# Delta rule: late keys on ScalarE, another order on VectorE, outputs turned in two steps, substitution cut elsewhere

## Chip, cores and metric

The kernel runs on one core of a Trainium2 chip. The metric is device time of one execution in microseconds (us); lower is better. TensorE (PE) multiplies and transposes, VectorE (DVE) and ScalarE (ACT) work on what it leaves in PSUM, GpSimd (POOL) does small work in SBUF, and SyncE (SP) asks for the transfers. Each engine runs its own list of instructions in order; semaphores are the only link between the lists.

## The reference, cut to what matters

Two transformer-like layers in float32, 512 tokens of width 1024. The change touches the first layer's gated delta rule (8 heads, keys and values of 128) and what surrounds it: the gate projection `z` before it and the output projection `w_out` behind it.

```python
def gdn_chunked(q, k, v, g, beta):
    ...
    lmat = jnp.where(strict, a_in, 0.0) + jnp.eye(CHUNK, dtype=a_in.dtype)
    sol = lax.linalg.triangular_solve(lmat, rhs, left_side=True, lower=True, unit_diagonal=True)
    u, w = sol[..., :dv], sol[..., dv:]
    ...
    def step(state, xs):
        u_i, w_i, qk_i, q_i, k_i, gl = xs
        v_new = u_i - jnp.einsum("bhcd,bhde->bhce", w_i, state)
        o = jnp.einsum("bhcd,bhde->bhce", q_i, state) + jnp.einsum("bhij,bhje->bhie", qk_i, v_new)
        state = state * gl[..., None, None] + jnp.einsum("bhcd,bhce->bhde", k_i, v_new)
        return state, o
...
o_a = gdn_chunked(q, k, v, g, beta)
o_a = rms_norm(o_a, gdn_norm_w) * jax.nn.silu(z_a.reshape(bsz, s, GDN_HEADS, GDN_DV).astype(f32))
...
mix = jnp.concatenate([o_a, o_s], axis=-1) @ w_out
```

## The kernel before, in words

Every large product is computed in three matmuls of a rounded format: each operand is split into a high part (ScalarE copies it, `split` L1418 for weights, `act_split` L1426 for activations) and a low part (VectorE subtracts, L2090 and L2099), and TensorE adds high by high, high by low and low by high (L657 to L659). So each block of weights passes through ScalarE, then VectorE, then TensorE; `w_high`, `w_low` and `w_used` count it. Four blocks lie in `w_raw`, two in split form. One block of the gate projection is 24 matmuls of 512 columns.

The gate projection has 16 blocks, `gated(0)` to `gated(15)` on each engine (L888, L1634, L2377). On ScalarE and VectorE `gated(i)` splits the weights of block i + 2; on ScalarE it also applies silu to block i (L1641 and L1646, counted in `z_silu`). `gated(14)` and `gated(15)` split the first two blocks of `w_out`. The blocks of the gate are spread between the parts of the delta rule, so that TensorE has work while the others prepare the next part. Blocks 8 to 15 are the delta rule's own gate; block i goes to bank i % 2.

**The substitution.** Triangular blocks of 32 rows are inverted on VectorE alone: 31 steps of two instructions (`eliminate`, L2393 and L2396), cut into five parts that stand between the splits of `gated(1)` to `gated(5)`. Two transposes (L2413, L2416) hand the inverses to TensorE, whose `merge_in_32` waits for the first.

**The walk.** Four chunks c of 128 tokens, each in two halves q of four heads. TensorE per chunk: `turn_kv` (keys and values to token order, L966 and L968), `k_state` (L976), `q_state` (L985), `solve` (L996), half a gate block, `outputs` (L1007 for the state, L1010 for the output), the other half block. ScalarE: `scaled_v` (L1713, the turned values scaled into `VS`), `faded_q` (L1722), `o_squares` (L1729). VectorE, in this order from the second chunk on: `late_k` (L2449, the turned keys scaled into `KB`, which `outputs` reads; none in the last chunk), `less_state` (L2456, subtracts the state's part; `solve` waits for it), `o_normed` of the chunk before (L2498 and L2499), `solved` (L2465), `stated` (L2475 and L2481, new state and output sum), `gated(11 + c)`, `o_sum` (L2489 to L2491, sums of squares; GpSimd raises them to a power, L3002). `less_state` waits for `d_vs` from `scaled_v` and for `d_ks` from `k_state`.

**Behind the walk.** TensorE runs `gated(15)`, then `o_turn` of all chunks (L1022, 32 transposes, waits for `d_normed`), then the first block of rows of `w_out` (`row_block`, L698 to L700, four tiles in the order 1, 2, 3, 0). Before each tile it waits for VectorE's `o_gated` (L2506, output times gate, eight instructions), counted in `d_gated`. On VectorE the list there is: split of `gated(14)`, `o_sum`, split of `gated(15)`, `o_normed`, `o_gated`.

## Time and profile before

| | us |
|---|---|
| median of 3 runs (1625.51 to 1627.35) | 1627.12 |
| the profiled execution's own time | 1626.75 |
| its span | 1624.9 |
| TensorE busy | 1586.6 (98%) |
| VectorE busy | 931.4 (57%) |
| ScalarE busy | 671.5 (41%) |
| GpSimd busy | 170.3 (10%) |

The time of a run is the span and 1.85 us around it. A busy TensorE row is modelled (matmuls overlap), so idle time on it is read from the starts of its instructions. The granted clock is at its full level (2.4 GHz) in all 40 slices of the page.

### The profile page before, as it was taken

Reading aid. Unit: us, or ns where it says so; the run is one execution under the profiler, and the core shown is the slowest. Engines: PE = TensorE matmul, PEld = TensorE weight load, DVE = VectorE, ACT = ScalarE, POOL = GpSimd, SP = SyncE. Lnnn points to the kernel's source line nnn. Section 1 sums busy time; section 2 is a strip of 40 time slices with the busy share of each in tenths; the row PEclk is TensorE's granted clock in tenths of the full one; section 3 lists DMA queues with packets and bytes.
Section 4 is the critical chain, followed back from the end, with each engine's and each line's share of the span. In section 5 each row is a group of like instructions: output and inputs, shape, how many; then the busy total and the mean of one; then the engine's idle time right before and its main releaser. Section 6 shows DMA issues by size and latency. Waiting matters only on the chain.

```text
span 1624.9 us, 21269 instructions
## 1 busy us (share of the span) xinstructions
PE 1586.6 (98%) x8221; PEld 1306.4 (80%) x8221; DVE 931.4 (57%) x1390; ACT 671.5 (41%) x1159; POOL 170.3 (10%) x191
## 2 busy tenths in 40 slices
PE   7999999999999999999999999999999999999998
PEld 6877878788787877788888788778778888888886
DVE  5678858856636677766434547555556533333334
ACT  5464456554334333344323454444444422232321
POOL 2011215510001000000000133311000000000000
PEclk9999999999999999999999999999999999999999
DMA  6354224220164886632323133122224233323232
GB/s 197 91 118 121 74 78 104 78 67 27 63 222 136 292 270 225 208 113 84 120 91 129 34 102 85 54 71 65 65 78 130 65 103 90 103 91 103 91 101 67
DMA packets 195400, 179.08 MB, mean 110 GB/s; under 512 B 5982, under 2 KB 175021, under 8 KB 192244
## 3 DMA queue, kind: packets, MB, share of 16 engines
q1 hardware_dynamic: 191888, 169.56, 34.2%
q10 hardware_dynamic: 2276, 6.95, 1.3%
q0 software_dynamic: 1152, 1.44, 0.5%
q8 instruction: 55, 0.90, 0.2%
q14 instruction: 29, 0.24, 0.0%
HBM read 173.58 MB, written 4.58 MB: 110 GB/s over the span
## 4 chain that ended last, share of the span: by engine, by line
PE 90%; DVE 5%; ACT 2%; DMA 2%; issue 1%; POOL 0%; SPq 0%; DVEq 0%; ACTq 0%; POOLq 0%
PE acc L657 17%; PE acc L658 16%; PE acc L659 16%; PE acc L698 7%; PE acc L700 7%; PE acc L699 7%; PE acc L1195 2%; PE acc L1197 2%; PE acc L713 2%; PE acc L711 2%; PE acc L712 2%; PE acc L1196 2%; DMA early<-decay_rows 1%; PE acc L1339 1%; DVE w_low L2090 1%
## 5 line engine op out<-in xcount | busy, mean ns | idle before, releaser
L2090 DVE TENSOR_TENSOR w_low<-w_raw,w_high 128x1024 fp32r<-128x1024 f32 x230 | 285.0, 1240 | 529.8 <-ACT w_high L1418 529.4
L1418 ACT ACTIVATE w_high<-w_raw 128x1024 fp32r<-128x1024 f32 x224 | 237.3, 1059 | 633.8 <-PE acc L659 380.4
L657 PE MATMUL acc<-h_high,w_high 128*128 128x512 f32 (+1 forms) x1248 | 487.7, 391 | 8.3 <-DVE w_low L2090 2.8
L659 PE MATMUL acc<-h_high,w_low 128*128 128x512 f32 (+1 forms) x1248 | 480.1, 385 | 0.0
L658 PE MATMUL acc<-h_low,w_high 128*128 128x512 f32 (+1 forms) x1248 | 479.9, 385 | 0.0
L657 PEld LDWEIGHTS acc<-h_high,w_high 128*128 128x128 f32 x1248 | 235.3, 189 | 68.4 <-issue 17.9
L659 PEld LDWEIGHTS acc<-h_high,w_low 128*128 128x128 f32 x1248 | 235.1, 188 | 46.9
L658 PEld LDWEIGHTS acc<-h_low,w_high 128*128 128x128 f32 x1248 | 235.3, 189 | 45.3 <-issue 1.2
L698 PE MATMUL acc<-w_high,act_high 128*128 128x512 f32 x496 | 193.4, 390 | 2.8 <-DVE arena L2810 1.5
L700 PE MATMUL acc<-w_high,act_low 128*128 128x512 f32 x496 | 193.0, 389 | 0.0
L699 PE MATMUL acc<-w_low,act_high 128*128 128x512 f32 x496 | 193.0, 389 | 0.0
L698 PEld LDWEIGHTS acc<-w_high,act_high 128*128 128x128 f32 x496 | 93.1, 188 | 23.1 <-DVE arena L2810 1.9
L700 PEld LDWEIGHTS acc<-w_high,act_low 128*128 128x128 f32 x496 | 93.1, 188 | 19.3
L699 PEld LDWEIGHTS acc<-w_low,act_high 128*128 128x128 f32 x496 | 93.1, 188 | 19.2
L2208 DVE SCALAR_TENSOR_TENSOR arena<-acc,conv_params,arena 128x511 f32<-128x511 f32 (+2 forms) x108 | 80.6, 746 | 2.5
L2595 DVE SCALAR_TENSOR_TENSOR arena<-acc,params,arena 128x511 f32<-128x511 f32 x88 | 65.6, 746 | 1.5
L2099 DVE TENSOR_TENSOR act_low<-arena,act_high 128x512 fp32r<-128x512 f32 x78 | 53.0, 685 | 16.8 <-ACT act_high L1426 16.8
L1426 ACT ACTIVATE act_high<-arena 128x512 fp32r<-128x512 f32 x78 | 47.9, 620 | 28.4 <-PE acc L700 21.1
L2894 POOL TENSOR_SCALAR small<-small 128x1 f32<-128x1 f32 x17 | 4.0, 234 | 382.6 <-ACT arena L1442 382.6
L1969 ACT ACTIVATE arena<-acc,small 128x512 f32<-128x512 f32 x32 | 21.7, 684 | 50.7 <-DVE small L2763 50.7
L1195 PE MATMUL acc<-w_high,h_high 128*128 128x512 f32 x96 | 37.7, 392 | 1.6 <-DVE h_low L2145 1.0
L711 PE MATMUL acc<-h_high,act_high 128*128 128x512 f32 x96 | 37.5, 391 | 0.0
(388 smaller groups left out, 1942.5 us busy)
## 6 DMA issues: line engine op xcount, KB each, us to landing
w_raw<-w_in SPq DMA_DIRECT2D x68, 512.0 KB, 3.9
w_raw<-w_mlp SPq DMA_DIRECT2D x64, 512.0 KB, 3.8
w_raw<-w_up SPq DMA_DIRECT2D x44, 512.0 KB, 4.0
arena<-w_ada SPq DMA_DIRECT2D x13, 1024.0 KB, 8.0
w_raw<-w_out SPq DMA_DIRECT2D x24, 512.0 KB, 3.3
early<-w_ada SPq DMA_DIRECT2D x11, 1024.0 KB, 6.5
w_raw<-w_down SPq DMA_DIRECT2D x22, 512.0 KB, 3.3
w_raw<-w_branch_gate SPq DMA_DIRECT2D x16, 512.0 KB, 3.9
```

What stands on the lines that cost most here:

```text
L657: pe.matmul(out_, wh, xh, start=start, stop=False)
L658: pe.matmul(out_, wh, xl, start=False, stop=False)
L659: return pe.matmul(out_, wl, xh, start=False, stop=stop)
L698: pe.matmul(o, AH[:, r, tc], WH[:, s, fc], start=k_is_0, stop=False)
L699: pe.matmul(o, AH[:, r, tc], WL[:, s, fc], start=False, stop=False)
L700: m = pe.matmul(o, AL[:, r, tc], WH[:, s, fc], start=False, stop=False)
L711: pe.matmul(o, AH[:, r, tc], wh[:, i, fc], start=False, stop=False)
L1195: pe.matmul(o, xh, WH[:, n % 2, wc], start=k == 0, stop=False)
L1418: f(WH[:, off % 2, :], RAW[:, off % 4, :], ACT.Copy).then_inc(sem("w_high"), 1)
L2090: tt(WL[:, off % 2, :], RAW[:, off % 4, :], WH[:, off % 2, :].bitcast(F32), ALU.subtract).then_inc(sem("w_low"), 1)
L2208: stt(tap(n)[:, lag:T], PS[:, conv_bank(n), 0:T - lag], CW[:, at:at + 1], tap(n)[:, lag:T], ALU.mult, ALU.add).then_inc(sem("conv_step"), 1)
L2595: stt(o, PS[:, ffn_bank(q, j), 0:T - lag], w, o, ALU.mult, ALU.add).then_inc(sem("ffn_step"), 1)
```

## The change

1. `late_k` leaves VectorE (two instructions of 128x512 per chunk) and becomes eight instructions of 128x128 per chunk on ScalarE, right behind `scaled_v`.
2. VectorE's list per chunk is written in another order: `less_state` first, then `solved`, then `o_sum` and (behind `stated`) `o_normed` of the chunk before, then the split.
3. Behind the walk VectorE runs `o_sum`, split 14, `o_normed`, all eight `o_gated`, and only then split 15. ScalarE applies silu to block 15 before it splits weights for `gated(15)`. TensorE turns the outputs of chunks 0 to 2 between the two halves of `gated(15)` and those of chunk 3 behind it; `o_gated` and the waits of `row_block` follow that order (first halves of chunks 0 to 2, second halves, then chunk 3).
4. The substitution's parts are cut after 8, 5, 5, 6 and 7 steps and no longer after 7, 6, 6, 6 and 6.

```diff
@@ TensorE
-            def o_turn(c):
-                pe.wait_ge(sem("d_o"), 2 * NT)
+            def o_turn(c, q):
                 if c == NT - 1:
-                    pe.wait_ge(sem("z_silu"), 16)
-                for q in range(2):
-                    pe.wait_ge(sem("d_normed"), 2 * c + q + 1)
-                    for h in range(4 * q, 4 * q + 4):
-                        m = pe.transpose(PS[:, (2 * c + 2) % 8 + q, (h % 4) * P:(h % 4 + 1) * P], GQ[:, 8 * c + h, :],
-                                         IDN)
-                    m.then_inc(sem("d_o_turned"), 1)
+                    pe.wait_ge(sem("z_silu"), 15 + q)
+                else:
+                    pe.wait_ge(sem("d_o"), 2 * NT)
+                pe.wait_ge(sem("d_normed"), 2 * c + q + 1)
+                for h in range(4 * q, 4 * q + 4):
+                    m = pe.transpose(PS[:, (2 * c + 2) % 8 + q, (h % 4) * P:(h % 4 + 1) * P], GQ[:, 8 * c + h, :], IDN)
+                m.then_inc(sem("d_o_turned"), 1)
...
-            gated(15)
-            for c in range(NT):
-                o_turn(c)
-            row_block(0, WO_N, 0, WO_A, True, lambda t: pe.wait_ge(sem("d_gated"), 2 * ((t + 3) % 4) + 2),
+            gated(15, [0])
+            for q in range(2):
+                for c in range(NT - 1):
+                    o_turn(c, q)
+            gated(15, [1])
+            for q in range(2):
+                o_turn(NT - 1, q)
+            row_block(0, WO_N, 0, WO_A, True, lambda t: pe.wait_ge(sem("d_gated"), (t + 3) % 4 + 4 + (t == 0)),
                       tiles=[1, 2, 3, 0], used_by=0)
@@ ScalarE
+            def late_k(c, q):
+                if c:
+                    act.wait_ge(sem("d_out"), 2 * c - 1 + q)
+                for h in range(4 * q, 4 * q + 4):
+                    m = f(KB[:, h, :], PS[:, 2 + 3 * q, (h % 4) * P:(h % 4 + 1) * P], ACT.Copy, scale=kds[:, c, h:h + 1])
+                m.then_inc(sem("d_kd"), 1)
...
             for q in range(2):
                 scaled_v(0, q)
+            for q in range(2):
+                late_k(0, q)
...
-                if c == NT - 1:
+                if c < NT - 1:
+                    for q in range(2):
+                        late_k(c, q)
+                else:
                     act.wait_ge(sem("d_qs"), 2 * NT - 2)
...
-            gated(15)
+            used(0, Z_N + 15)
+            f(z_gate(7), PS[:, 1, :], ACT.Silu).then_inc(sem("z_silu"), 1)
+            split(0, Z_N + 17)
@@ VectorE
-            eliminate(31, 24)
+            eliminate(31, 23)
             gated(2)
-            eliminate(24, 18)
+            eliminate(23, 18)
             gated(3)
-            eliminate(18, 12)
+            eliminate(18, 13)
             gated(4)
-            eliminate(12, 6)
+            eliminate(13, 7)
             gated(5)
-            eliminate(6, 0)
+            eliminate(7, 0)
...
-            def late_k(c, q):
-                dve.wait_ge(sem("d_turned"), 2 * c + q + 1)
-                if c:
-                    dve.wait_ge(sem("d_out"), 2 * c - 1 + q)
-                tt(KB[:, 4 * q:4 * q + 4, :], bank(2 + 3 * q), heads(kds, c, q), ALU.mult).then_inc(sem("d_kd"), 1)
...
-                dve.wait_ge(sem("d_o_turned"), 2 * c + q + 1)
+                dve.wait_ge(sem("d_o_turned"), 3 * q + c + 1 if c < NT - 1 else 7 + q)
                 dve.wait_ge(sem("z_silu"), 12 + 4 * q)
...
-            for q in range(2):
-                late_k(0, q)
...
-            for q in range(2):
-                o_sum(0, q)
             gated(11)
             mixed = arena(16 * T, 16, T)
             for c in range(1, NT):
-                if c < NT - 1:
-                    for q in range(2):
-                        late_k(c, q)
                 for q in range(2):
                     less_state(c, q)
                 for q in range(2):
-                    o_normed(c - 1, q)
+                    solved(c, q)
                 for q in range(2):
-                    solved(c, q)
+                    o_sum(c - 1, q)
                 if c == NT - 1:
                     for j in range(2):
                         act_split(0, j, WO_A, mixed)
                 for q in range(2):
                     stated(c, q)
-                gated(11 + c)
                 for q in range(2):
-                    o_sum(c, q)
-            gated(15)
+                    o_normed(c - 1, q)
+                if c < NT - 1:
+                    gated(11 + c)
+            for q in range(2):
+                o_sum(NT - 1, q)
+            gated(14)
             for q in range(2):
                 o_normed(NT - 1, q)
-            for c in range(NT):
-                for q in range(2):
-                    o_gated(c, q)
+            for c in range(NT - 1):
+                o_gated(c, 0)
+            for c in range(NT - 1):
+                o_gated(c, 1)
+            for q in range(2):
+                o_gated(NT - 1, q)
+            gated(15)
```

Where instructions now stand, at the three places that the prediction speaks of. Rows of the changed kernel carry its own line numbers; the names are the functions of the section above.

VectorE, third chunk (c = 2), before. In order: split of `gated(12)`, `o_sum` of chunk 1 (the second half left out), `late_k`, `less_state`, `o_normed` of chunk 1 (second half left out), `solved`.

```order
L2090 TENSOR_TENSOR w_low<-w_raw,w_high 128x1024
L2489 TENSOR_REDUCE small<-arena 128x4
L2490 TENSOR_TENSOR small<-small 128x4
L2491 TENSOR_SCALAR small<-small 128x4
...
L2449 TENSOR_TENSOR early<-acc,small 128x512 x2
L2456 SCALAR_TENSOR_TENSOR early<-acc,small,early 128x128 x8
L2498 TENSOR_TENSOR small<-small 128x4
L2499 TENSOR_TENSOR arena<-arena,small 128x512
...
L2465 TENSOR_TENSOR early<-acc,small 128x512 x2
```

VectorE at the same place, changed: split (L2108), `less_state` (L2467), `solved` (L2476), `o_sum` (L2500 to L2502), `stated` (L2486, L2492), `o_normed` (L2509, L2510); the second halves of the last three are left out.

```order
L2108 TENSOR_TENSOR w_low<-w_raw,w_high 128x1024
L2467 SCALAR_TENSOR_TENSOR early<-acc,small,early 128x128 x8
L2476 TENSOR_TENSOR early<-acc,small 128x512 x2
L2500 TENSOR_REDUCE small<-arena 128x4
L2501 TENSOR_TENSOR small<-small 128x4
L2502 TENSOR_SCALAR small<-small 128x4
...
L2486 SCALAR_TENSOR_TENSOR early<-early,small,acc 128x128 x4
L2492 TENSOR_TENSOR arena<-arena,acc 128x512
...
L2509 TENSOR_TENSOR small<-small 128x4
L2510 TENSOR_TENSOR arena<-arena,small 128x512
```

Between the split and `less_state` stood `o_sum` and `late_k`; now nothing stands there, and `o_normed` has moved behind `stated`.

VectorE behind the walk, before: split of `gated(15)`, `o_normed` of the last chunk (second half left out), `o_gated`, the next activation splits.

```order
L2090 TENSOR_TENSOR w_low<-w_raw,w_high 128x1024
L2498 TENSOR_TENSOR small<-small 128x4
L2499 TENSOR_TENSOR arena<-arena,small 128x512
...
L2506 SCALAR_TENSOR_TENSOR arena<-acc,params,arena 128x4x128 x8
L2099 TENSOR_TENSOR act_low<-arena,act_high 128x512 x2
```

The same place, changed: the first split is that of `gated(14)`, the second, behind `o_gated` (L2517), that of `gated(15)`.

```order
L2108 TENSOR_TENSOR w_low<-w_raw,w_high 128x1024
L2509 TENSOR_TENSOR small<-small 128x4
L2510 TENSOR_TENSOR arena<-arena,small 128x512
...
L2517 SCALAR_TENSOR_TENSOR arena<-acc,params,arena 128x4x128 x8
L2108 TENSOR_TENSOR w_low<-w_raw,w_high 128x1024
L2117 TENSOR_TENSOR act_low<-arena,act_high 128x512 x2
```

One split that stood ahead of `o_normed` and `o_gated` now stands behind both.

ScalarE, from the split of `gated(12)` to the end of the third chunk, before: split, silu, `scaled_v`, `faded_q`, `o_squares`.

```order
L1418 ACTIVATE w_high<-w_raw 128x1024
L1646 ACTIVATE arena<-acc 128x512
L1713 ACTIVATE early<-acc,small 128x128 x8
L1722 ACTIVATE arena<-acc,small 128x128 x8
L1729 ACTIVATE arena<-arena 128x512 x2
```

Changed, with `scaled_v` at L1716 and the new `late_k` at L1725.

```order
L1421 ACTIVATE w_high<-w_raw 128x1024
L1649 ACTIVATE arena<-acc 128x512
L1716 ACTIVATE early<-acc,small 128x128 x8
L1725 ACTIVATE early<-acc,small 128x128 x8
L1733 ACTIVATE arena<-acc,small 128x128 x8
L1740 ACTIVATE arena<-arena 128x512 x2
```

Eight instructions are added between `scaled_v` and `faded_q`; the same stands in the first two chunks, and nothing is added in the last.

## Rows read from the trace of the kernel before

**Rows 1.** The page: busy time by engine; the chain that ended last, by engine.

```profile
PE 1586.6 (98%) x8221; PEld 1306.4 (80%) x8221; DVE 931.4 (57%) x1390; ACT 671.5 (41%) x1159; POOL 170.3 (10%) x191
...
PE 90%; DVE 5%; ACT 2%; DMA 2%; issue 1%; POOL 0%; SPq 0%; DVEq 0%; ACTq 0%; POOLq 0%
```

**Rows 2.** TensorE's waits, 285 to 435 us: total us, times, longest.

```profile
PE acc L996 <- DVE early L2456: 1.9, 2, 1.4
PE acc L657 <- DVE w_low L2090: 1.7, 2, 1.3
...
PE acc L1022 <- DVE arena L2499: 0.7, 1, 0.7
```

**Rows 3.** Stretches: chunks 1, 2, 3, then behind; length, busy by engine, clock.

```profile
370.26:386.44 16.18, 16.18 (x121) 15.14 (x120) 11.43 (x30) 7.04 (x20) 1.89 (x2) 1.00 0.10 33
386.44:404.40 17.96, 16.59 (x121) 15.29 (x120) 12.61 (x33) 7.04 (x20) 2.00 (x2) 1.00 0.09 31
404.40:419.64 15.24, 14.32 (x98) 12.83 (x96) 10.45 (x25) 7.88 (x22) 2.00 (x2) 1.00 0.11 36
419.64:430.72 11.08, 9.51 (x57) 7.87 (x56) 7.29 (x15) 4.33 (x7) 2.00 (x2) 1.00 0.28 94
```

**Rows 4.** Timeline of TensorE: start, length, line, tile, count, [idle before, releaser].

```profile
375.58 1.95 PE L996 MATMUL acc<-early,arena 128*128 128x128 f32 x16
...
393.29 2.19 PE L996 MATMUL acc<-early,arena 128*128 128x128 f32 x16 [1.37 <-DVE early L2456]
...
407.56 2.19 PE L985 MATMUL acc<-early,arena 128*128 128x128 f32 x16 [0.34 <-ACT early L1713]
410.33 2.19 PE L996 MATMUL acc<-early,arena 128*128 128x128 f32 x16 [0.58 <-DVE early L2456]
...
425.08 2.78 PE L1022 MATMUL acc<-masks,arena 128*128 128x128 f32 x24
...
430.72 0.47 PE L698 MATMUL acc<-w_high,act_high 128*128 128x512 f32 x1 [0.75 <-DVE arena L2506]
```

**Rows 5.** Timeline of VectorE in the walk and behind it.

```profile
387.79 1.22 DVE L2090 TENSOR_TENSOR w_low<-w_raw,w_high 128x1024 fp32r<-128x1024 f32 x1 [2.03 <-ACT w_high L1418]
...
390.91 1.29 DVE L2449 TENSOR_TENSOR early<-acc,small 128x512 f32<-128x512 f32 x2
392.12 2.15 DVE L2456 SCALAR_TENSOR_TENSOR early<-acc,small,early 128x128 f32<-128x128 f32 x8
...
426.43 1.23 DVE L2090 TENSOR_TENSOR w_low<-w_raw,w_high 128x1024 fp32r<-128x1024 f32 x1 [2.23 <-ACT w_high L1418]
...
429.17 5.35 DVE L2506 SCALAR_TENSOR_TENSOR arena<-acc,params,arena 128x512 f32<-128x512 f32 x8
```

**Rows 6.** Timeline of ScalarE in the walk and behind it.

```profile
388.14 2.17 ACT L1713 ACTIVATE early<-acc,small 128x128 f32<-128x128 f32 x8
...
404.94 1.06 ACT L1418 ACTIVATE w_high<-w_raw 128x1024 fp32r<-128x1024 f32 x1 [0.55 <-PE acc L659]
...
426.31 0.58 ACT L1646 ACTIVATE arena<-acc 128x512 f32<-128x512 f32 x1
```

**Rows 7.** Timelines of VectorE, then GpSimd, in the substitution.

```profile
298.49 1.23 DVE L2090 TENSOR_TENSOR w_low<-w_raw,w_high 128x1024 fp32r<-128x1024 f32 x1
299.63 0.36 DVE L2393 TENSOR_TENSOR acc<-acc,early 128x192 f32<-128x192 f32 x1
...
304.74 2.01 DVE L2090 TENSOR_TENSOR w_low<-w_raw,w_high 128x1024 fp32r<-128x1024 f32 x1
...
322.94 2.11 DVE L2413 STREAM_TRANSPOSE arena<-early 128x1024 f32<-128x1024 f32 x1
...
297.70 5.45 POOL L2982 TENSOR_TENSOR small<-small 128x32 f32<-128x32 f32 x1
```

**Rows 8.** Waits without a releaser over the whole span, TensorE and ScalarE.

```profile
PE acc L657 <- issue: 2.2, 1, 2.2
...
ACT act_high L1426 <- issue: 2.0, 1, 2.0
```

## The prediction

> **What bounds the kernel now.** I read the page first, then TensorE's waits in the part of the program that the change touches, then that part cut into stretches, then the three engines' timelines. TensorE is busy 98% of the span and carries 90% of the chain that ended last [rows 1], so only time in which TensorE stands still, or is given other work, can change the end; what another engine gains counts only where TensorE waits for it. The change leaves TensorE's matmuls and transposes as they are. Its waits here are few [rows 2]: 1.9 us for `less_state`, 1.7 us for low halves of gate weights during the substitution, 0.7 us for `o_normed`, and, seen on single instructions, 0.34 us for `scaled_v` and 0.75 us for `o_gated` [rows 4]. Listed idle time is less than what is lost, since an instruction behind a gap also runs longer (2.19 against 1.95 us). The stretches show the loss whole [rows 3]: chunk 2 has the same 121 TensorE instructions as chunk 1 and takes 17.96 against 16.18 us. A sum of such losses is the most that the change can win: chunk 2, chunk 3, the part behind the walk, and the substitution. The granted clock is 1.00 in all four stretches, so nothing here is a matter of clock.
>
> **Chunk 2: 1.78 us.** In chunk 1 `solve` starts 375.58 - 370.26 = 5.32 us into the chunk without a wait, in chunk 2 it starts 6.85 us in, at 393.29 [rows 3, 4]. The cause is VectorE's list: its split ends at 387.79 + 1.22 = 389.01, then come 1.9 us of `o_sum` and from 390.91 `late_k`, and `less_state` starts only at 392.12 [rows 5]. In the new order nothing stands in between. `scaled_v` starts at 388.14 and is done in two halves of 1.08 us, at 389.22 and 390.31 [rows 6]; `less_state` needs 2.15 us for both halves, so they are done at about 390.3 and 391.4. TensorE wants them at 386.44 + 5.32 = 391.76 and 0.9 us later: 1.4 and 1.2 us to spare. The whole loss of 17.96 - 16.18 = 1.78 us goes.
>
> What was in the way lies elsewhere now. `o_sum` and `solved` fall into VectorE's wait for TensorE (it was busy 12.61 of 17.96 us, and loses `late_k`). `o_normed`, two halves, 1.5 us (from 426.43 + 1.23 = 427.66 to 429.17 [rows 5]), stands ahead of the split, where VectorE idled 2.03 us for ScalarE's high half [rows 5]; if that cover were gone, the 1.2 us ahead of `solve` still stand behind it. `late_k` costs ScalarE eight instructions of the form of `scaled_v`, 2.17 us against 1.29 us on VectorE [rows 5, 6]. It starts at 390.31 and ends at 392.5; `outputs`, which reads its result, begins 9.9 us into the chunk, at 396.3, and `faded_q` after that. ScalarE is busy 7.04 us of a chunk [rows 3], so 2.17 more fit. In chunk 0 it pushes the split behind it by half a microsecond; that weight is multiplied 14 us later. All this costs nothing.
>
> **Chunk 3: 1.3 of 1.72 us.** Chunk 3 is chunk 1 without eight transposes of keys (0.87 us: 24 take 2.78 us, the last of them overlapping what follows [rows 4]) and without the state's eight matmuls (1.79 us, estimated from the eight of `solve`, 1.95 us with such an overlap): 16.18 - 2.66 = 13.52 us, against 15.24 [rows 3]. The 1.72 us are lost ahead of `q_state` and `solve` [rows 4]. The chunk now starts at 386.44 + 16.18 = 402.62. In chunk 2 `scaled_v` starts 388.14 - 386.44 = 1.70 us into the chunk; so 404.32 here, halves done at 405.40 and 406.49. `q_state`, which overwrites what `scaled_v` reads, wants them at 402.62 + 0.87 + 1.79 = 405.28 and 0.9 us later, 406.18; with 0.1 us for the signal the second half starts at 406.59, 0.41 us late. `less_state` follows at 406.5 and 407.6, wanted from 407.5 and 408.4: no wait. So 0.41 us of the loss stays, 1.3 go.
>
> In this I took ScalarE's split to begin 0.26 us into the chunk: in chunk 2 it fits with silu, 1.06 and 0.58 us with a little overlap, into the 1.70 us ahead of `scaled_v`. In chunk 3 it began at 404.94, 0.54 us after 404.40 [rows 6], with no cause that the rows name. If these 0.28 us stay, the gain is 1.0.
>
> **Behind the walk: 1.1 of 2.14 us.** Before, the stretch takes 11.08 us [rows 3] for 24 gate matmuls (425.08 - 419.64 = 5.44) and 32 transposes (about 3.5): 8.94, so 2.14 are lost, to `o_normed` behind the split of `gated(15)` and then to `o_gated`. Now it starts at 402.62 + 13.52 + 0.41 = 416.55. Half of `gated(15)` ends at 419.3, 24 transposes at 422.0, the other half at 424.8. VectorE: `outputs` of chunk 3 ends at 413.7, `faded_q` (as `scaled_v`, from its first half on) at 415.3, `stated` at 416.1, then `o_normed` of chunk 2 to 417.6 (wanted at 419.3), `o_sum` to 419.5, split to 420.7, `o_normed` of chunk 3 to 422.2, three `o_gated` of 5.35 / 8 = 0.67 us [rows 5] to 424.2.
>
> The fourth `o_gated` reads the gate's second half, and that is the new bound: silu of block 15 cannot start before the block ends at 424.8. With about 0.26 us for the signal (425.08 to silu at 426.31, less the split ahead of it) and 0.58 us for silu [rows 6] it is done at 425.64; the fourth `o_gated` then takes until about 426.35. Before, two `o_gated` from 429.17 let `row_block` start at 430.72, 0.19 us after the second's time, so now 426.55. The stretch takes 10.0 us and gains 1.1. Tile 0's last `o_gated` ends at about 429.0, wanted at 426.55 + 18 matmuls = 430.6. Split 15, now behind `o_gated`, is done by 430.3; TensorE wants it after 24 matmuls, at 432.0. Nothing is queued behind it that is late: the activation splits have a full block's 5.44 us.
>
> **Substitution: nothing.** Its 31 steps and the splits between them run on VectorE without a gap up to the transpose at 322.94 (none of the rows there carries an idle time [rows 7]), and `merge_in_32` waits for that transpose. The new cuts only move splits: the first by one step, about 0.8 us (two instructions such as the one of 0.36 us), from 298.49 to 299.3, so that `gated(4)` waits; the second stays at 304.74, since as many steps and splits precede it; the third and fourth come 0.8 to 0.9 us earlier, which takes most of the 1.7 us [rows 2] that `gated(5)` and `gated(7)` wait. But TensorE then waits for 322.94 + 2.11 = 325.05 as before. What it does not lose earlier it loses there: 0. The bounds are a gain of 1.7 us (if VectorE were not the chain) and a loss of 0.8.
>
> A rule could speak against the moved split. At 298.49 it took its usual 1.23 us, although GpSimd ran one instruction from 297.70 to 303.15 [rows 7]; so I price the overlap at 0. The Trainium skill ("SBUF — State Buffer", section "Who interferes with whom") says that VectorE, in an instruction with two inputs in SBUF, and GpSimd share one pair of ports under an exclusive lock, and that the later one waits for the whole instruction of the other. By that rule a split at 299.3 would end 3.9 us later and the sum would be -0.3 us; by the row it is -4.2.
>
> **Sum.** 1.78 + 1.3 + 1.1 + 0 = 4.2 us. The profiled execution took 1626.75 us, so its like would take 1622.6; the median of the runs is 0.37 us higher, and from it I forecast 1627.12 - 4.2 = 1622.9. All that follows the walk moves forward as a block: the rows show no wait of TensorE there that ends by a fixed time.
>
> **Rivals.**
> - *The tail is not won.* If VectorE reaches its fourth `o_gated` over 1.4 us later than I have it, its list and not silu bounds the tail; For it: GpSimd's powers stand between `o_sum` and `o_normed`, and VectorE was busy 7.29 of 11.08 us there [rows 3]. Against it: 1.4 us of slack. Won is then 3.1 us: 1624.0.
> - *The substitution gives too.* If the earlier splits of its later parts also free the end of the chain, up to 1.7 us come on top: 1621.2. Against it: the transpose at 322.94 has all 31 steps ahead of it.
> - *GpSimd blocks the moved split.* The instruction from 297.70 to 303.15 holds the split at 299.3 until it ends, 3.9 us, and the steps, the transpose and `merge_in_32` with it: 4.2 - 3.9 = 0.3 us remain, 1626.8. The row of 298.49 speaks against it. (It is the skill's rule above.)
> - *It ends slower: stalls of issue.* ScalarE's list becomes 24 instructions longer and VectorE's six shorter, so all that follows, in all loops up to the end, stands elsewhere in their streams. Waits without a releaser exist: 2.2 us on TensorE, 2.0 us on ScalarE [rows 8]. One new one of 2.1 us on the path leaves 2.1 us of gain, 1625.0; from the second on the change has won nothing, and three give 4.2 - 6.3 = -2.1, so 1629.2. Against it: in the whole span there is hardly one of this size per engine.
>
> **How the numbers follow.** Forecast (3.6 to 4.8 us won): 0.62. Tail not won, or one stall: 0.18. Substitution gives too: 0.07. Moved split blocked, or the gain lost in another way: 0.08. Slower: 0.05. A measurement of this kernel can tell 0.2%, 3.25 us, from no change; so faster means below 1623.9. Faster is the forecast, the third case and a third of the second: 0.62 + 0.07 + 0.06 = 0.75. Within 0.2%: the rest of the second and the fourth: 0.20. Slower: 0.05. The range takes the forecast's bounds and the second and third case nearly whole: 1621.4 to 1624.8.
>
> **What would show it.** Right: chunk 2 takes 16.2 us from `turn_kv` to `turn_kv`, with no wait ahead of `solve`; chunk 3 takes about 13.9, with a short wait of `q_state` for `scaled_v`; from the start of `gated(15)` to `row_block` 10.0 us, with `row_block` waiting for `o_gated` and `o_gated` for silu; `gated(4)` waits for its low half and `merge_in_32` still starts at about 325.2. Wrong: a wait of `outputs` for `late_k`, of `solve` for `less_state`, of the last transposes for `o_normed`, or a later `merge_in_32`.

## The result, and the profile after

| | before | after |
|---|---|---|
| median of five runs (range) | 1627.12 (1625.51 to 1628.72) | 1619.31 (1618.98 to 1621.91) |
| the profiled execution's own time | 1626.75 | 1620.31 |
| its span | 1624.9 | 1618.5 |

The ratio is 0.9962 (95% interval 0.9951 to 0.9973): 0.4% faster. The forecast was 1622.9 with a range of 1621.4 to 1624.8; the median lies below the range. What has to be explained is therefore not whether the change won its 4.2 us, but where another 3.6 us came from.

The page of the kernel after: busy time by engine and the chain by engine, to hold against [rows 1].

```profile
PE 1584.5 (98%) x8221; PEld 1303.5 (81%) x8221; DVE 928.1 (57%) x1384; ACT 677.4 (42%) x1183; POOL 171.3 (11%) x191
...
PE 90%; DVE 4%; DMA 2%; ACT 2%; issue 1%; SPq 0%; POOL 0%; DVEq 0%; ACTq 0%
```

TensorE has the same 8221 instructions and still bounds the kernel. VectorE has lost six instructions, ScalarE has gained 24.

The same stretches as in [rows 3], kernel after: chunks 1, 2 and 3, then the tail from `gated(15)` to `row_block` (length, busy time by engine, granted clock, DMA share, GB/s).

```profile
367.97:384.15 16.18, 16.18 (x121) 15.14 (x120) 10.80 (x29) 9.11 (x28) 1.99 (x2) 1.00 0.11 33
384.15:400.32 16.17, 16.17 (x121) 15.14 (x120) 11.70 (x32) 9.10 (x28) 2.00 (x2) 1.00 0.11 34
400.32:414.32 14.00, 13.94 (x98) 12.68 (x96) 10.51 (x26) 7.88 (x22) 2.37 (x2) 1.00 0.11 39
414.32:424.21 9.89, 9.35 (x58) 7.84 (x56) 8.58 (x19) 3.35 (x6) 2.91 (x2) 1.00 0.15 53
```

Against [rows 3] the stretches gain 0, 1.79, 1.24 and 1.19 us: 60.46 - 56.24 = 4.22 us. TensorE's waits from 285 to 435 us, kernel after, answer to [rows 2]:

```profile
PE acc L657 <- DVE w_low L2108: 1.1, 2, 0.5
PE acc L916 <- DVE arena L2431: 0.5, 1, 0.5
...
PE acc L698 <- DVE arena L2517: 0.3, 1, 0.3
PE acc L1022 <- ACT arena L1768: 0.2, 1, 0.2
```

No wait of `solve` for `less_state` and none for `o_normed` is left. The rows of TensorE that answer to [rows 4]:

```profile
373.29 1.95 PE L996 MATMUL acc<-early,arena 128*128 128x128 f32 x16
...
389.47 1.95 PE L996 MATMUL acc<-early,arena 128*128 128x128 f32 x16
...
403.21 2.19 PE L985 MATMUL acc<-early,arena 128*128 128x128 f32 x16
405.23 1.95 PE L996 MATMUL acc<-early,arena 128*128 128x128 f32 x16
...
417.04 2.78 PE L1022 MATMUL acc<-masks,arena 128*128 128x128 f32 x24
...
423.26 0.66 PE L1022 MATMUL acc<-masks,arena 128*128 128x128 f32 x4 [0.25 <-ACT arena L1768]
424.21 0.47 PE L698 MATMUL acc<-w_high,act_high 128*128 128x512 f32 x1 [0.29 <-DVE arena L2517]
```

`solve` starts 5.32 us into both chunk 1 and chunk 2. In chunk 3 only `q_state` (403.21) comes late. At the end the last four transposes wait for silu of block 15 and `row_block` for the fourth `o_gated`. VectorE, to hold against [rows 5]:

```profile
385.50 1.23 DVE L2108 TENSOR_TENSOR w_low<-w_raw,w_high 128x1024 fp32r<-128x1024 f32 x1 [0.42 <-ACT w_high L1421]
387.06 2.16 DVE L2467 SCALAR_TENSOR_TENSOR early<-acc,small,early 128x128 f32<-128x128 f32 x8 [0.34 <-ACT early L1716]
...
420.28 2.06 DVE L2517 SCALAR_TENSOR_TENSOR arena<-acc,params,arena 128x512 f32<-128x512 f32 x3
423.31 3.38 DVE L2517 SCALAR_TENSOR_TENSOR arena<-acc,params,arena 128x512 f32<-128x512 f32 x5 [0.97 <-ACT arena L1768]
```

`less_state` now follows the split and waits only for `scaled_v`. Three `o_gated` are done at 422.34, and VectorE then stands 0.97 us until silu has finished. ScalarE, to hold against [rows 6]:

```profile
385.86 2.16 ACT L1716 ACTIVATE early<-acc,small 128x128 f32<-128x128 f32 x8
387.85 2.23 ACT L1725 ACTIVATE early<-acc,small 128x128 f32<-128x128 f32 x8
...
400.58 1.06 ACT L1421 ACTIVATE w_high<-w_raw 128x1024 fp32r<-128x1024 f32 x1 [0.27 <-PE acc L659]
...
422.61 0.60 ACT L1768 ACTIVATE arena<-acc 128x512 f32<-128x512 f32 x1 [6.49 <-PE acc L659]
```

`late_k` ends at 390.08; `outputs` of that chunk starts at 394.01.

**The rest lies ahead of the change.** `gated(3)`, the block during which the first moved split runs, starts on TensorE at 294.40 us before and at 292.35 after: 2.05 of the 6.44 us between the two profiled executions exist before any changed instruction matters. The granted clock is part of this. A slice of the page is 41 us long and shows 90% or more in all 40 slices of both kernels; stretches of 5 us show more. Two of them in the kernel before, the first in front of the change and the second far behind it:

```profile
125.00:130.00 5.00, 4.90 (x26) 4.39 (x25) 4.93 (x7) 2.00 (x4) 0.57 (x1) 0.66 0.54 166
...
1265.00:1270.00 5.00, 3.99 (x21) 4.02 (x22) 4.20 (x8) 3.42 (x9) 0.88 (x2) 0.66 0.29 105
```

The same two places in the kernel after:

```profile
125.00:130.00 5.00, 4.90 (x32) 4.14 (x29) 4.93 (x7) 1.76 (x4) 1.95 (x2) 1.00 1.03 138
...
1260.00:1265.00 5.00, 5.00 (x32) 5.00 (x31) 4.18 (x11) 3.70 (x9) 0.24 (x1) 0.66 0.21 74
```

At the second place both executions ran part of the 5 us at the lower of the two clock levels (1.2 GHz), at the first only the one before did. TensorE at the first place, where L842 and L807 are transposes far ahead of the change, before:

```profile
124.63 1.09 PE L842 MATMUL acc<-masks,arena 128*128 128x128 f32 x8 [1.63 <-DVE arena L2262]
125.83 1.61 PE L807 MATMUL acc<-masks,arena 128*128 128x128 f32 x8
...
129.74 0.39 PE L657 MATMUL acc<-h_high,w_high 128*128 128x512 f32 x1
```

And after:

```profile
124.24 1.09 PE L842 MATMUL acc<-masks,arena 128*128 128x128 f32 x8 [1.40 <-DVE arena L2280]
125.44 1.09 PE L807 MATMUL acc<-masks,arena 128*128 128x128 f32 x8
...
127.73 0.39 PE L657 MATMUL acc<-h_high,w_high 128*128 128x512 f32 x1
```

The same eight transposes take 1.61 against 1.09 us, and a distance of 0.39 us between the two executions at L842 has grown to 2.01 us by the second L657. So 1.62 us here are clock; the 0.39 us stood there before the clock fell, and nothing here explains them. The profiles divide the 6.44 us into 2.05 ahead of the change, 0.21 in the substitution (`gated(3)` to `merge_in_32`: 30.85 and 30.64 us), 4.22 in the walk and behind it; the remaining -0.04 lies elsewhere. (The kernel after had one more low stretch, at 516 us; it cost nothing, as the last section shows.)

### The profile page after: what moved, and what is told of

It reads as the page before. It is cut to its first block, busy times and chain, and to the rows that moved or that the text cites. A ratio compares the mean times of both kernels' runs of the same rounds, so it can differ in the third digit from the quotient of the medians.

```text
span 1618.5 us, 21287 instructions
## 1 busy us (share of the span) xinstructions
PE 1584.5 (98%) x8221; PEld 1303.5 (81%) x8221; DVE 928.1 (57%) x1384; ACT 677.4 (42%) x1183; POOL 171.3 (11%) x191
## 4 chain that ended last, share of the span: by engine, by line
PE 90%; DVE 4%; DMA 2%; ACT 2%; issue 1%; SPq 0%; POOL 0%; DVEq 0%; ACTq 0%
PE acc L657 16%; PE acc L658 16%; PE acc L659 16%; PE acc L698 7%; PE acc L700 7%; PE acc L699 7%; PE acc L1198 2%; PE acc L1200 2%; PE acc L1199 2%; PE acc L713 2%; PE acc L711 2%; PE acc L712 2%; DMA early<-decay_rows 1%; PE acc L1342 1%; PE acc L1326 1%
## 5 line engine op out<-in xcount | busy, mean ns | idle before, releaser
L2108 DVE TENSOR_TENSOR w_low<-w_raw,w_high 128x1024 fp32r<-128x1024 f32 x230 | 284.4, 1237 | 529.8 <-ACT w_high L1421 529.4
L657 PE MATMUL acc<-h_high,w_high 128*128 128x512 f32 (+1 forms) x1248 | 487.9, 391 | 5.9 <-issue 2.2
L657 PEld LDWEIGHTS acc<-h_high,w_high 128*128 128x128 f32 x1248 | 234.9, 188 | 66.2 <-issue 16.8
```

Of the source, the lines that this page charges most:

```text
L657: pe.matmul(out_, wh, xh, start=start, stop=False)
L2108: tt(WL[:, off % 2, :], RAW[:, off % 4, :], WH[:, off % 2, :].bitcast(F32), ALU.subtract).then_inc(sem("w_low"), 1)
```

## Experiments

Two theories for the missing 3.6 us: *chance*, the granted clock differs from execution to execution and the five executions of the kernel before happened to get less of it, as those after got more; or *the change*, which would have to be worth 6 us or more somewhere. And three mechanisms of the prediction: the order on VectorE wins the chunks; silu of block 15 bounds the tail; the cuts give nothing.

The table holds all runs: stages from TensorE's starts in each profile, medians and ratios against the kernel before on the same chip. "Tail" is `gated(15)` to `row_block`.

| | chunk 1 | chunk 2 | chunk 3 | tail | sum | median (runs) | ratio |
|---|---|---|---|---|---|---|---|
| before | 16.18 | 17.96 | 15.24 | 11.08 | 60.46 | | |
| before_again | 16.18 | 17.94 | 15.25 | 11.09 | 60.46 | 1624.62 (11) | 0.9994 [0.9985, 1.0003] |
| after_again | 16.18 | 16.17 | 14.00 | 9.89 | 56.23 | 1621.36 (9) | 0.9974 [0.9964, 0.9984] |
| after_beside | 16.18 | 16.17 | 14.00 | 9.89 | 56.24 | 1622.01 (11) | 0.9979 [0.9970, 0.9988] |
| walk_only | 16.18 | 16.17 | 14.00 | 11.09 | 57.43 | 1622.24 (12) | 0.9985 [0.9976, 0.9993] |
| tail_only | 16.18 | 17.94 | 15.22 | 9.89 | 59.23 | 1623.42 (10) | 0.9994 [0.9985, 1.0003] |
| cuts_only | 16.18 | 17.93 | 15.24 | 11.09 | 60.44 | 1624.09 (11) | 0.9996 [0.9988, 1.0005] |
| late_k_on_vector | 16.18 | 16.17 | 14.24 | 9.89 | 56.47 | 1621.24 (10) | 0.9977 [0.9968, 0.9986] |
| scalar_late_k_old_order | 16.75 | 16.74 | 14.98 | 9.89 | 58.35 | 1623.24 (10) | 0.9988 [0.9979, 0.9998] |
| silu_late | 16.18 | 16.17 | 14.00 | 10.90 | 57.24 | 1621.51 (1) | |
| block15_whole | 16.18 | 16.17 | 14.00 | 8.85 | 55.20 | 1620.48 (6) | 0.9970 [0.9958, 0.9982] |
| block15_again | 16.18 | 16.17 | 14.00 | 8.85 | 55.20 | 1620.19 (5) | 0.9965 [0.9951, 0.9979] |

A stage repeats to 0.03 us where the edit does not touch it; the medians of one and the same kernel move by some tenths up to 2.7 us (1619.31, 1621.36 and 1622.01 for the kernel after). So mechanisms are judged by the stages.

**Both kernels again: before_again, after_again, after_beside.** No edit.

> The kernel before, unchanged, to see how much its own executions differ. Two theories on the 2.0 us that the profile of the changed kernel gained ahead of the first changed instruction (TensorE ran at its lower clock level for 3.4 us from 126.2 us on in the profile before, and not in that of after). Theory 'chance': the place and number of such stretches differ from execution to execution of one kernel, so this profile shows them at other places than 126 us, and its executions spread over 2 to 3 us. Theory 'tied to the kernel': the stretch from 126 us on is there again, at the same place, and the time is 1627 us with little spread. Both: ratio 1.000.

> The changed kernel, unchanged. Theory 'chance': the stretches of lower clock lie elsewhere than at 516 and 1260 us, the median comes nearer to what the changed stretches gained by the trace (chunk 2 1.8, chunk 3 1.3, behind the walk 1.2, substitution 0.2: 4.5 us, ratio 0.9972) than the 6.2 us of the first comparison (0.9962). Theory 'tied to the kernel': ratio 0.996 or below again, since the changed kernel loses less to the lower clock.

> The changed kernel, unchanged, for comparison in the same call. If the first comparison's 7.8 us between the medians were chance of the granted clock on top of 4.2 us of change: ratio 0.9974, 4.2 us, again, and executions at .999 at 1618.7 to 1619.3 against the kernel before at 1622.3 to 1623.8. If the change itself were worth more than 6 us: ratio 0.996 and, at equal clock, 6 us apart.

Measured beside each other the two kernels are 1624.99 - 1621.36 = 3.6 and 1625.10 - 1622.01 = 3.1 us apart, the ratios 0.9974 and 0.9979, or 4.2 and 3.4 us. All executions of the two kernels whose clock is on record, sorted by the mean granted clock of each (those of the kernel before come from the comparisons of all runs below; those of the kernel after include the five of the first comparison):

| mean granted clock | before: executions, median | after: executions, median | difference |
|---|---|---|---|
| .999 | 20, 1623.45 | 5, 1619.10 | 4.35 |
| .998 | 38, 1624.93 | 6, 1620.14 | 4.79 |
| .997 | 20, 1626.21 | 9, 1621.89 | 4.32 |
| .996 | 8, 1628.05 | 1, 1622.51 | |
| .995 | 0 | 4, 1623.53 | |
| all | 86, 1624.93 | 25, 1621.36 | 3.57 |

At the three clocks that both kernels have several executions of, the change is worth 4.3 to 4.8 us; 6 us or more is excluded. From .999 to .996 each thousandth of mean clock costs the kernel before about 1.5 us (0.001 of 1620 us is 1.6). The mean is a rough measure, since it also counts low stretches that cost nothing.

*Chance* holds in so far as the clock makes the difference: three of the first comparison's five executions after had .999, which only 2 of the 20 later ones had; the profiled one before had .997, and 1627.12 is more than the kernel before took in all but 8 of 86 later executions. The profiled one (1626.75) is not among the five times before, and the clocks of these are not on record, so that they too were low is inferred from their times. In two points plain chance does not fit. The places are not random: before_again ran at the lower clock at the same two places as the first profile, as *tied to the kernel* said, though its median is 1624.62 and not 1627; after_again did so at 1260 us again, but not at 516. And the draws of the first comparison were too far out: all five times before are 1625.51 or more, as are 24 of the 86 later ones, and five independent draws would do that in some 2 cases of 1000 (an estimate from this share). What held the clock low in the one set and high in the other stays open. Open too is whether the change itself gets the lower clock more often: 14 of its 25 executions are at .997 or less, against 28 of 86 before, and it fell to .995 four times, the kernel before never. This would be why the medians of all executions lie no more than 3.57 us apart.

**Parts alone: walk_only, tail_only, cuts_only.** walk_only adds `late_k` on ScalarE and the new order of the walk:

```diff
             for c in range(1, NT):
-                if c < NT - 1:
-                    for q in range(2):
-                        late_k(c, q)
                 for q in range(2):
                     less_state(c, q)
                 for q in range(2):
-                    o_normed(c - 1, q)
-                for q in range(2):
                     solved(c, q)
+                for q in range(2):
+                    o_sum(c - 1, q)
...
```

> The walk alone: late_k on ScalarE and VectorE's new order in the chunks; the part behind the walk and the cuts of the substitution as before. By the prediction's terms chunk 2 takes 16.2 us (1.8 less), chunk 3 13.9 (1.3 less): 3.1 us, ratio 0.9981, and the wait behind the walk stays 2.1 us or so. Rival: the three parts hang together, and with the old tail the gain of the walk is given back there (VectorE reaches split, o_normed and o_gated no earlier than before): ratio 0.9995 or more.

TensorE behind the walk in walk_only:

```profile
425.20 1.36 PE L1022 MATMUL acc<-masks,arena 128*128 128x128 f32 x8 [0.74 <-DVE arena L2505]
427.32 0.47 PE L698 MATMUL acc<-w_high,act_high 128*128 128x512 f32 x1 [0.76 <-DVE arena L2512]
```

Both waits of the old tail are there, and the stages win 60.46 - 57.43 = 3.03 us: the chunks' share. tail_only leaves the order of the walk as it was; its edits on ScalarE and VectorE are those of point 3 of the change, and on TensorE:

```diff
-            gated(15)
-            for c in range(NT):
-                o_turn(c)
+            gated(15, [0])
+            for q in range(2):
+                for c in range(NT - 1):
+                    o_turn(c, q)
+            gated(15, [1])
```

> The part behind the walk alone (turned outputs between the halves of gated(15), o_gated ahead of the last split, silu ahead of the split on ScalarE); walk and cuts as before. The prediction's term: from the start of gated(15) to row_block 10.0 us for 11.08, with o_gated waiting for silu: 1.1 us less, chunks 2 and 3 still 18.0 and 15.2 us. Rival: with the old walk VectorE comes late to its fourth o_gated and silu doesn't bound it: 11 us or more and no gain.

Here the tail is 9.89 us and the chunks are the old ones; by its ratio alone the 1.23 us of the stages could not be told from no change. TensorE in tail_only:

```profile
391.24 2.19 PE L996 MATMUL acc<-early,arena 128*128 128x128 f32 x16 [1.36 <-DVE early L2461]
...
426.50 0.66 PE L1022 MATMUL acc<-masks,arena 128*128 128x128 f32 x4 [0.25 <-ACT arena L1755]
```

3.03 + 1.23 = 4.26 us: the two parts add up to the whole and do not lean on each other. cuts_only:

```diff
-            eliminate(31, 24)
+            eliminate(31, 23)
...
-            eliminate(6, 0)
+            eliminate(7, 0)
```

> The substitution's new cuts alone. By the prediction nothing: merge_in_32 starts 325.2 us into the span less whatever the lower clock did ahead of it, the same distance (30.9 us) behind the first matmul of gated(3) as before; 0 to 0.25 us, ratio 1.000. Rival: the cuts free the chain and give 1.7 us: ratio 0.999.

Its ratio cannot be told from 1. From `gated(3)` to `merge_in_32` it takes 30.54 us, 0.31 less than before, a little more than the 0 to 0.25 expected, and far from the rival's 1.7. Its rows (TensorE, waits of 285 to 330 us) are nearly those of the changed kernel:

```profile
PE acc L657 <- DVE w_low L2090: 1.0, 2, 0.6
PE acc L916 <- DVE arena L2413: 0.4, 1, 0.4
```

0.7 us of the 1.7 us that TensorE waited for low halves are gone, and 0.4 come back at once as a wait of `merge_in_32` for the transpose.

**Which half of the walk's edit wins: late_k_on_vector, scalar_late_k_old_order.** The first keeps `late_k` on VectorE behind `less_state`, with the rest of the change; the second has `late_k` on ScalarE and `o_sum` and `o_normed` nearly where they stood of old. The edit of the first, against the changed kernel:

```diff
                 for q in range(2):
                     less_state(c, q)
+                if c < NT - 1:
+                    for q in range(2):
+                        late_k(c, q)
```

> The changed kernel with late_k back on VectorE, behind less_state and not ahead of it. Theory 'order': what mattered is that nothing stands ahead of less_state; late_k, 1.3 us, then falls into VectorE's wait for solve, chunks 1 to 3 take 16.2, 16.2 and 14.0 us as in the changed kernel, difference 0. Rival 'engine': VectorE needs the time that ScalarE took over, solved comes late and outputs waits for it: some tenths to 1.3 us per chunk more.

The edit of the second, against the changed kernel (`o_sum` of chunk 0 goes behind the split of `gated(11)`):

```diff
             gated(11)
+            for q in range(2):
+                o_sum(0, q)
...
                 for q in range(2):
-                    solved(c, q)
+                    o_normed(c - 1, q)
                 for q in range(2):
-                    o_sum(c - 1, q)
+                    solved(c, q)
...
                 if c < NT - 1:
                     gated(11 + c)
+                    for q in range(2):
+                        o_sum(c, q)
```

> The changed kernel with late_k on ScalarE, but VectorE's chunks in the old order (o_sum ahead of less_state, o_normed behind it). Theory 'order': less_state starts 1.2 us earlier than before, still 0.3 us late, so chunk 2 takes 16.6 to 16.8 us (not 16.2); chunk 3 has no late_k and keeps most of its loss, 14.8 to 15.2 us: 1.3 to 1.9 us more than the changed kernel. Rival 'engine': taking late_k off VectorE was enough: 16.2 and 14.0 us.

VectorE in late_k_on_vector, chunk 2:

```profile
387.04 2.16 DVE L2461 SCALAR_TENSOR_TENSOR early<-acc,small,early 128x128 f32<-128x128 f32 x8 [0.33 <-ACT early L1716]
389.11 1.28 DVE L2454 TENSOR_TENSOR early<-acc,small 128x512 f32<-128x512 f32 x2
390.54 0.69 DVE L2470 TENSOR_TENSOR early<-acc,small 128x512 f32<-128x512 f32 x1
```

TensorE in scalar_late_k_old_order, chunks 2 and 3:

```profile
390.26 2.19 PE L996 MATMUL acc<-early,arena 128*128 128x128 f32 x16 [0.17 <-DVE early L2467]
...
407.01 2.19 PE L996 MATMUL acc<-early,arena 128*128 128x128 f32 x16 [0.58 <-DVE early L2467]
```

Moving `late_k` to another engine is not what wins: on VectorE, behind `less_state`, it fits into the wait for `solve` (389.11 to 390.39, `solved` from 390.54), and chunk 2 takes the same 16.17 us. (Chunk 3 takes 0.24 us more, although it has no `late_k` in either version; the last section comes back to this.) With the old order 0.57 us of chunk 2 stay lost although `late_k` is gone, since `o_sum` (1.9 us) still stands ahead of `less_state`; so of the 1.79 us some 1.22 belong to `late_k` and 0.57 to `o_sum`. Chunk 1 loses the same there, which brings the loss to 2.12 us against an expected 1.3 to 1.9, because in this kernel `o_sum` of chunk 0 stands behind a split too, which it did not in the kernel before. What wins is that nothing stands between the split and `less_state`, whichever engine does the work.

**What bounds the tail: silu_late, block15_whole, block15_again.** silu_late lets ScalarE split weights before it applies silu to block 15:

```diff
-            used(0, Z_N + 15)
-            f(z_gate(7), PS[:, 1, :], ACT.Silu).then_inc(sem("z_silu"), 1)
-            split(0, Z_N + 17)
+            gated(15)
```

> The changed kernel with one thing undone: ScalarE splits the weights of gated(15) before it applies silu to block 15, as in the kernel before. Theory (silu of block 15 is what the tail waits for): the split takes 1.06 us and started 0.10 us less idle, so silu starts about 0.97 us later, and the last four transposes, the fourth o_gated and row_block with it: the stretch from gated(15) to row_block takes 9.89 + 0.97 = 10.9 us, all else as in the changed kernel (16.18, 16.17, 14.00). Rival (VectorE's own list bounds it): 9.9 us as now, since VectorE stands idle for 0.97 us ahead of its fourth o_gated.

ScalarE in silu_late:

```profile
422.97 1.06 ACT L1421 ACTIVATE w_high<-w_raw 128x1024 fp32r<-128x1024 f32 x1 [6.55 <-PE acc L659]
423.93 0.58 ACT L1649 ACTIVATE arena<-acc 128x512 f32<-128x512 f32 x1
```

TensorE behind it:

```profile
424.56 0.66 PE L1022 MATMUL acc<-masks,arena 128*128 128x128 f32 x4 [1.25 <-ACT arena L1649]
425.51 0.47 PE L698 MATMUL acc<-w_high,act_high 128*128 128x512 f32 x1 [0.29 <-DVE arena L2515]
```

Silu starts 0.96 us after the start of the split, and the tail is 1.01 us longer. (This is one execution, and it is read by its stages only.) block15_whole goes the other way: TensorE runs block 15 in one piece and turns all outputs behind it, so that silu has 32 transposes of time (VectorE keeps split 15 behind `o_gated`, which goes chunk by chunk again; ScalarE keeps silu first):

```diff
-            gated(15, [0])
-            for q in range(2):
-                for c in range(NT - 1):
-                    o_turn(c, q)
-            gated(15, [1])
+            gated(15)
+            for c in range(NT):
+                o_turn(c)
```

> The changed kernel with the old order on TensorE behind the walk: gated(15) whole, then all 32 transposes, chunk by chunk (VectorE's o_gated chunk by chunk too, still ahead of the last split). If silu of block 15 bounds row_block, as the prediction says, the 24 transposes of chunks 0 to 2 (2.7 us) now cover silu's 0.26 + 0.58 us and VectorE's first two o_gated: from the start of gated(15) to row_block about 9.0 us for 9.9, 0.9 us less than the changed kernel. Rival: VectorE's list bounds it (o_gated starts only when o_normed of chunk 3 is done): 9.9 us or more.

> block15_whole once more, beside the changed kernel in the same call. Theory (the granted clock of an execution has nothing to do with the form of the tail): executions at a mean clock of .999 turn up and take 1618.0 us, 1 us less than the changed kernel's 1619.0; at .997 about 1620.3. Rival (this form lowers the clock each time): again no execution above .997, and a median within 0.3 us of the changed kernel's.

TensorE in block15_whole:

```profile
421.18 3.65 PE L1022 MATMUL acc<-masks,arena 128*128 128x128 f32 x32
424.59 0.48 PE L698 MATMUL acc<-w_high,act_high 128*128 128x512 f32 x1
```

No wait is left in the tail: 8.85 us, 1.04 less than in the changed kernel. This is the best version of the study, 55.20 against 56.23 and 60.46 us in its stages. Its medians, 1620.48 and 1620.19, come from 11 executions of which nine are at .996 and .997; two at .999 took 1617.83 and 1618.55, against 1618.73 to 1619.61 for the changed kernel at that clock. That the form lowers the clock each time is excluded by these two. The ratios of the two kernels overlap, so the last microsecond is shown by the stages and not by the medians.

## Why the prediction was wrong, and where it was right

- **The step that failed is the one from the sum to the time.** It read "the median of the runs is 0.37 us higher, and from it I forecast 1627.12 - 4.2 = 1622.9", with a range built from the bounds of the change alone. Three runs were taken as the kernel's time, and a difference of clock between executions was put at nothing: the prediction's one word on it, "nothing here is a matter of clock", holds for the four stretches (1.00 in all, before and after), but not for the execution. The same kernel takes 1622.25 to 1628.65 us, mostly the longer the lower its granted clock. The miss of 3.6 us divides so: the base was 2.2 us too high (the median of the 86 later executions is 1624.93), the five executions after were 2.05 us below the median of all 25 (1621.36), and 0.6 us go the other way, since those two medians lie 3.57 us apart and not 4.2. From 1624.93 the same sum gives 1620.7. That is near 1621.36, but still 1.4 above 1619.31, so no better base alone would have met the five executions. The range should have carried the spread of single executions, some 3 us each way (less for a median of five), beside the change's own bounds.
- **The sum itself** came out: 4.2 us forecast, 4.22 in the four stretches and 0.21 in the substitution. What follows moved forward as a block, as forecast: the two profiled executions are 6.51 us apart at `row_block` and 6.4 at the end of the span.
- **Chunk 2** (1.78 us): 1.79, with `solve` 5.32 us into the chunk, as worked out. Shown by walk_only, and its cause by scalar_late_k_old_order.
- **Chunk 3** (1.3 us, 13.93): 1.24, 14.00. The first half of `q_state` starts 0.23 us late (403.21) and `solve` follows 2.02 us later and not 1.79, another 0.23; 0.46 us in place of 0.41, so the mechanism is right and the term 0.07 us off. (The 0.1 us for the signal in this term has no row beside it; from the end of silu to VectorE's start, 423.21 to 423.31, the kernel after shows as much.) The 0.28 us of ScalarE that had been put aside did not return here, but they do in late_k_on_vector (14.24).
- **Behind the walk** (1.1 us, 10.0): 1.19, 9.89. Silu as the bound is shown from both sides by silu_late (+1.01) and block15_whole (-1.04). The price sat 0.1 us high: silu began 0.20 us after the block's last matmul (0.26 in the sum) and ended 8.89 us into the stretch, against 9.09; `row_block` then followed 1.00 us later, against 0.91. VectorE's slack was smaller than worked out: it stood 0.97 us for silu, not 1.4.
- **Substitution** (0): 0.21 us here, 0.31 in cuts_only. The first split moved by 0.79 us and `gated(4)` waits 0.55 us, as foretold. But the ground, that `merge_in_32` waited for the transpose, was not quite so, and one wait was put down to the wrong split: `gated(5)` waited for the second (304.74 + 2.01 = 306.75 [rows 7]; TensorE went on at 306.90), which by the prediction stays. Its wait fell from 1.31 to 0.55 us only because `gated(4)` now loses time first; only the fourth split, moved forward by 0.77 us, took a wait away, the 0.38 us of `gated(7)`. TensorE in the kernel before, then in the kernel after:

```profile
325.25 0.21 PE L916 MATMUL acc<-arena 32*32 32x32 f32 x1
```

```profile
322.99 0.21 PE L916 MATMUL acc<-arena 32*32 32x32 f32 x1 [0.47 <-DVE arena L2431]
```

  Before, the row has no wait: TensorE, held up for 1.7 us earlier [rows 2], came 0.2 us after the transpose had ended at 325.05 [rows 7]. VectorE's chain has not moved: that transpose starts 28.54 us after `gated(3)` before and 28.53 us after.
- **The rivals.** The tail was won; the substitution gave 0.21 of the 1.7 us of the second rival; no new stall of issue showed up (over the whole span the longest waits without a releaser are 2.2 us on TensorE and 2.0 us on ScalarE, as before). The moved split was not blocked. VectorE, then GpSimd, in the changed kernel:

```profile
297.23 1.23 DVE L2108 TENSOR_TENSOR w_low<-w_raw,w_high 128x1024 fp32r<-128x1024 f32 x1
...
302.69 2.00 DVE L2108 TENSOR_TENSOR w_low<-w_raw,w_high 128x1024 fp32r<-128x1024 f32 x1
```

```profile
295.65 5.44 POOL L2993 TENSOR_TENSOR small<-small 128x32 f32<-128x32 f32 x1
...
302.31 1.30 POOL L2976 TENSOR_TENSOR arena<-arena 128x512 f32<-128x512 f32 x1
303.55 2.29 POOL L2984 TENSOR_TENSOR arena<-arena 128x512 f32<-128x512 f32 x1
```

Beside GpSimd's long row on 128x32 the split takes its usual 1.23 us; beside its row on 128x512, to 303.61, it takes 2.00, and GpSimd's next row, which starts before the split's end at 304.69, takes 2.29 where others of its line take 1.29. The rule of the Trainium skill that the prediction weighed ("SBUF — State Buffer", section "Who interferes with whom") agrees with the second pair, where the split ends 1.08 us after GpSimd's row, and not with the first. (Spans on GpSimd are rough in a profile; why the first pair does not block stays open.)

## What to carry to other kernels

Price a change from the stretches that it touches, since these repeated here to 0.03 us, but take the spread of the whole kernel from more than three runs before giving a range: here executions of the same kernel lay 6 us apart, more than the whole change, and their medians went from 1623.45 to 1628.05 with the granted clock. Sort executions by clock before comparing them, and do not take the few runs of one comparison for independent draws. Where a wait is at stake, ask first what stands ahead of the awaited instruction on its own engine; reordering one list did here what moving work to another engine seemed to do. And when a split of work is meant to fill a wait, ask whether the later half's consumer (here silu of block 15) now has less time than before: leaving the block whole was 1 us better.

## What the runs showed of the hardware

- **The clock.** In a kernel whose TensorE is busy 98% of the span, single short stretches still run at 1.2 GHz. Their places recur, but are not hit each time. The two executions of the kernel before both had them at 125:130 and 1265:1270, and the three of the kernel after at about 1260 us; tail_only had 1.00 at both places. At 125 us TensorE had waited for VectorE 1.63 us (before), 1.90 (before_again) and 2.08 (walk_only) where the clock fell, and 1.40 (after) and 1.78 (after_again) where it did not; as 1.78 is more than 1.63, the length of this wait does not decide it alone. The Trainium skill ("TensorE: Matmul & The Clock Gate", Part 1) says of the start of a kernel that the same kernel runs a different number of matmuls at the lower clock from run to run. No run here was read for its start; in the middle, too, executions of one kernel differ, with medians of 1623.45 us at a mean clock of .999 and 1628.05 at .996.
- **A low stretch that costs nothing.** At 516 us the kernel after ran at 1.2 GHz, the kernel before at full clock: 16 matmuls on 128x512 (L1116, before L1113) took 3.51 us against 1.92. But behind them TensorE waited 1.55 us for VectorE in the kernel before and not at all in the kernel after. The same transposes (L751) ahead of and behind this place start 6.52 us apart (520.78 and 514.26) and 6.53 us apart (527.94 and 521.41) in the two.
- **ScalarE's 0.28 us.** In chunk 3 the weight split begins 0.55 us after ScalarE's last work in the kernel before [rows 6], and 0.27 us in the kernel after. All kernels with `late_k` on ScalarE show 0.27, and it stays at 0.54 to 0.55 in those that leave it on VectorE. ScalarE in late_k_on_vector:

```profile
400.83 1.06 ACT L1421 ACTIVATE w_high<-w_raw 128x1024 fp32r<-128x1024 f32 x1 [0.55 <-PE acc L659]
```

  So it comes and goes with instructions that stand ahead of it on ScalarE, though nothing waits for them there. The Trainium skill ("Runtime: NRT & Kernel Launch", section "Instruction fetch mechanics") says that an engine's instructions are fetched in blocks of 256 over a DMA queue of their own, at a cost that is mostly hidden; a delay at such a border would fit, but no run isolates it.
